# Glu gates ahead of a deferred row scaling, and the first tile's taps copied inside SBUF

### What is the reference?

```python
h = layer_norm(x) * (1.0 + sc1[:, None]) + sh1[:, None]
proj = h @ w_in[l]
a_val, a_gate, u_pool, gate_a, gate_b = jnp.split(
    proj, [COL_A_VAL, COL_A_GATE, COL_POOL, COL_GATE_A], axis=-1)

ya = a_val * jax.nn.sigmoid(a_gate)                  # the glu, 512 channels
ya = causal_dwconv(ya, w_dw_a[l], b_dw_a[l])         # 31 taps
ya = jax.nn.silu(layer_norm(ya, ln_a_g[l], ln_a_b[l]))
ya = ya @ w_pw_a[l]

pooled = causal_multiscale_pool(u_pool)              # windows 2, 4, 8, 16
yb = jnp.einsum("bsgc,gcd->bsgd", pooled, w_pool[l]).reshape(bsz, s, D_MODEL)
yb = yb * pool_scale[l]

merged = jax.nn.sigmoid(gate_a) * ya + jax.nn.sigmoid(gate_b) * yb
mix = merged @ w_out[l]
x = layer_norm(ALPHA * x + g1[:, None] * mix, ln1_g[l], ln1_b[l])
...
h = layer_norm(x) * (1.0 + sc2[:, None]) + sh2[:, None]
up = causal_dwconv(h @ w_up[l], w_dw_f[l], b_dw_f[l])
v, gt = jnp.split(up, 2, axis=-1)
f = (jax.nn.gelu(gt) * v) @ w_down[l]
x = layer_norm(ALPHA * x + g2[:, None] * f, ln2_g[l], ln2_b[l])
```

### What was edited?

From tile 2 on VectorE gates the first two glu blocks and only then scales the last 128 rows of the tile before (`mix_apply` of row block 3, until now the last step of that earlier tile's loop); their statistics follow after the third glu block. SyncE's queue stores these rows, and loads the next rows into row buffers 2 and 3, between the tap loads instead of ahead of them. In the first tile the taps are copied from `glu` to `taps` inside SBUF, half by SyncE's queue and half by ScalarE's; nothing of that tile goes to the device buffer but its last 16 columns, for the second tile. `glu` is padded by 16 zero columns for it, and the order of channels and phases within a shift is exchanged (in the weights too), which makes the store of a glu block phase by phase.

```diff
-    glu = at("glu", o_gs, [P, 4, 2, HB], BF16)
+    glu = at("glu", o_gs, [P, 4, 2, PAD + HB], BF16)
...
         def load_taps(it, c):
-            if it == 0 and c == 0:
-                e.wait_ge(q_zero.sem, 16)
-                e.wait_ge(*t_mod.at(3, 0))
-            if it > 0:
-                e.wait_ge(*t_conv.at(it - 1, c))
-            e.wait_ge(q_glu[c].sem, 16 * (it + 1))
+            if it == 0:
+                if c == 0:
+                    e.wait_ge(*p_set.at(0, 0))
+                    e.wait_ge(*t_mod.at(3, 0))
+                e.wait_ge(*v_glu.at(0, c))
+                for j in range(4):
+                    e.dma_start(out=taps[32 * j:32 * j + 16, 8 * c:8 * c + 8, :],
+                                in_=glu[:, c, 0, 4 - j:272 - j]).then_inc(q_tap[c].sem, 16)
+                return
+            e.wait_ge(*t_conv.at(it - 1, c))
+            if it == 1 and c == 0:
+                e.wait_ge(q_tail.sem, 16)
+            e.wait_ge(q_glu[c].sem, 16 * it)
             for j in range(4):
                 x0 = it * HB + PAD - 12 - j
                 e.dma_start(out=taps[32 * j:32 * j + 32, 8 * c:8 * c + 8, :],
-                            in_=glu_d[2 * c * P:(2 * c + 2) * P, x0:x0 + 268].rearrange("(g p) t -> p g t", g=8)).then_inc(
+                            in_=glu_d[2 * c * P:(2 * c + 2) * P, x0:x0 + 268].rearrange("(p g) t -> p g t", g=8)).then_inc(
                     q_tap[c].sem, 16)
...
-        e.wait_ge(*p_set.at(0, 1))
-        e.dma_start(out=glu_d[:, 0:PAD].rearrange("(c p) t -> p c t", p=P), in_=zeros[:, :, :]).then_inc(q_zero.sem, 16)
...
             for c in range(4):
                 load_taps(it, c)
+                if it > 1 and c == 0:
+                    store_x1(it - 2, 3)
+                    load_front(it + 1, 2)
+                if it > 1 and c == 1:
+                    load_front(it + 1, 3)
...
                 store_x1(it - 1, 2)
                 load_front(it + 2, 1)
-                store_x1(it - 1, 3)
-                load_front(it + 2, 2)
-                load_front(it + 2, 3)
...
         def store_glu(it, c):
+            if it == 0 and c == 0:
+                e.wait_ge(*t_mod.at(3, 0))
             e.wait_ge(*v_glu.at(it, c))
+            if it == 0:
+                for j in range(4):
+                    e.dma_start(out=taps[32 * j + 16:32 * j + 32, 8 * c:8 * c + 8, :],
+                                in_=glu[:, c, 1, 4 - j:272 - j]).then_inc(q_tap[c].sem, 16)
+                return
             e.dma_start(out=glu_d[2 * c * P:(2 * c + 2) * P, PAD + it * HB:PAD + (it + 1) * HB].rearrange(
-                "(p w) t -> p w t", w=2), in_=glu[:, c, :, :]).then_inc(
+                "(w p) t -> p w t", w=2), in_=glu[:, c, :, PAD:PAD + HB]).then_inc(
                 q_glu[c].sem, 16)
+
+        def store_tail():
+
+            e.dma_start(out=glu_d[:, HB:HB + PAD].rearrange("(c p) t -> p c t", p=P),
+                        in_=glu[:, :, :, HB:HB + PAD].rearrange("p c w t -> p (c w) t")).then_inc(q_tail.sem, 16)
...
             gate_glu(it, 0)
+            gate_glu(it, 1)
             if it > 1:
-                mix_stats(it - 2, 3)
-            gate_glu(it, 1)
+                mix_apply(it - 2, 3)
...
             gate_glu(it, 2)
+            if it > 1:
+                mix_stats(it - 2, 3)
             if 1 < it < last:
                 front_stats(ahead, 0)
...
-                if it > 0 and j in (1, 3, 5, 7):
+                if it > 0 and j in (1, 3, 5, 7) and (j < 7 or it == last):
                     mix_apply(it - 1, j // 2)
```

More of the change, by code:

```diff
@@ L143, in build_nc @@
     hT = [at("hT0", o_h0, [P, KC, T], BF16), at("hT1", o_h1, [P, KC, T], BF16)]
-    o_gs, o_r, o_y = take(4096), take(17280), take(8192)
-    glu = at("glu", o_gs, [P, 4, 2, HB], BF16)
+    o_gs, o_r, o_y = take(4352), take(17280), take(8192)
+    glu = at("glu", o_gs, [P, 4, 2, PAD + HB], BF16)
     zT = at("zT", o_gs, [P, 4, T], BF16)
@@ L179, in build_nc @@
     identf = at("identf", o_s, [P, NTAB])
-    zeros = at("zeros", o_w, [P, 8, PAD], BF16)
     g1b = at("g1b", o_ln1, [P, D])
@@ L201, in build_nc @@
     q_x2 = [sig("q_x2_%d" % i, 16) for i in range(2)]
-    q_zero = sig("q_zero", 16)
+    q_tail = sig("q_tail", 16)
     q_glu = [sig("q_glu%d" % c, 16) for c in range(4)]
@@ L241, in u_col, with taps_landed @@
         return cols[:, base + j * 44 + ch:base + j * 44 + ch + 1]
+    def taps_landed(it):
+        return 128 + 64 * it
     def k_front(it):
@@ L377, in sync_program @@
                     if s == 0:
-                        e.wait_ge(q_tap[3].sem, 64 * (it + 1))
+                        e.wait_ge(q_tap[3].sem, taps_landed(it))
                     load_res(it - 1, s)
@@ L591, in conv @@
             e.wait_ge(*free[b])
-            e.wait_ge(q_tap[c].sem, 64 * (it + 1))
+            e.wait_ge(q_tap[c].sem, taps_landed(it))
             for h in range(2):
@@ L864, in conv_out @@
                 if c == 0:
+                    e.wait_ge(q_tail.sem, 16)
                     for k in range(4):
-                        e.wait_ge(q_glu[k].sem, 16)
+                        e.wait_ge(q_tap[k].sem, taps_landed(0))
                 if c > 1:
@@ L920, in scalar_program @@
             store_glu(it, 3)
+            if it == 0:
+                store_tail()
             for g in range(1, 4):
@@ L1101, in gate_glu @@
             e.wait_ge(*a_sig.at(it, c))
-            e.tensor_tensor(out=glu[:, c, :, :], in0=by_phase(ps[:, b, :]), in1=by_phase(sc[:, sig_slot[c], :]),
+            e.tensor_tensor(out=glu[:, c, :, PAD:PAD + HB], in0=by_phase(ps[:, b, :]), in1=by_phase(sc[:, sig_slot[c], :]),
                             op=ALU.mult)._wait_ge(*t_a1.at(it, 2 * c)).then_inc(v_glu.sem, 1)
@@ L1376, in squares @@
                     for k in range(4):
-                        e.wait_ge(q_glu[k].sem, 16 * (it + 1))
+                        e.wait_ge(q_glu[k].sem, 16 * it)
                 e.tensor_tensor(out=squared(it, c), in0=here, in1=here, op=ALU.mult)._wait_ge(
                     *a_conv.at(it, 2 * c + 1)).then_inc(p_sq.sem, 1)
-        e.memset(zeros[:, :, :], 0.0).then_inc(p_set.sem, 1)
+        e.memset(glu[:, :, :, 0:PAD], 0.0).then_inc(p_set.sem, 1)
         e.memset(eps_t[:, :], EPS).then_inc(p_set.sem, 1)
@@ L1413, in gpsimd_program @@
                     for c in range(4):
-                        e.wait_ge(q_tap[c].sem, 64)
+                        e.wait_ge(q_tap[c].sem, taps_landed(0))
                     load_in(8)
@@ L1548, in _prep_shared @@
     lagged[1:CONV_K + 1] = w_dw_a[0][::-1]
-    table = np.zeros((4, 16, 2, 4, 32, 2), f)
+    table = np.zeros((4, 2, 16, 4, 32, 2), f)
     for j in range(4):
@@ L1554, in _prep_shared @@
                     d = 2 * (4 * q + j) + w_out_ - w_in_
-                    table[j, :, w_in_, q, :, w_out_] = lagged[d + 1].reshape(32, 16).T
+                    table[j, w_in_, :, q, :, w_out_] = lagged[d + 1].reshape(32, 16).T
     def chunk_cols(wm, n):
@@ L1565, in _prep_shared @@
         order += [12 + j, 20 + j]
-    win = np.ascontiguousarray(np.concatenate([chunk_cols(w_in[0], n) for n in order], axis=1))
+    by_group = np.arange(P).reshape(8, 16).T.ravel()
+    w_mix = w_in[0].copy()
+    w_mix[:, :8 * P] = w_in[0][:, :8 * P].reshape(D, 8, P)[:, :, by_group].reshape(D, 8 * P)
+    win = np.ascontiguousarray(np.concatenate([chunk_cols(w_mix, n) for n in order], axis=1))
     wout = np.ascontiguousarray(w_out[0].reshape(KC, P, D).transpose(1, 0, 2).reshape(P, KC * D))
@@ L1579, in _prep_shared @@
     lnv = np.ascontiguousarray(np.stack([ln1_g[0], ln1_b[0], ln2_g[0], ln2_b[0]], axis=0))
-    ident = np.concatenate([np.eye(P, dtype=f), np.tile(np.kron(np.eye(16, dtype=f), np.ones((2, 2), f)), (4, 1)),
+    ident = np.concatenate([np.eye(P, dtype=f), np.tile(np.kron(np.eye(16, dtype=f), np.ones((1, 2), f)), (8, 1)),
                             table.reshape(P, 2 * P)], axis=1)
```

### What did one profiled run look like?

One profiled execution on the slowest core, in us unless ns is written; L12 is line 12 of the kernel. 1 busy time (PEld: TensorE's weight loads), 2 busy tenths in 40 slices (PEclk: granted clock), 3 DMA queues, 4 the chain that ended last, 5 costly groups with the idle time before them and its releaser, 6 DMA issues.

```text
span 1641.9 us, 24843 instructions; the slowest of 8 cores (1632.4 to 1641.9 us)
## 1 busy us (share of the span) xinstructions
PE 1569.2 (96%) x8554; PEld 740.3 (45%) x8698; DVE 1235.8 (75%) x1775; ACT 864.2 (53%) x1655; POOL 573.5 (35%) x772
## 2 busy tenths in 40 slices
PE   2888899999999999999999999999999999999997
PEld 1434445454545444444444444444444444444443
DVE  2154787878778785898699698697796886985986
ACT  2365628282737364637637357275375374473650
POOL 1141444434343434427215234044053152241340
PEclk9999999999999999999999999999999999999999
DMA  9997656767675756998622212222112221122101
GB/s 177 160 188 191 166 155 131 181 129 179 132 178 126 178 128 157 220 193 204 193 90 91 64 60 83 77 77 71 72 70 71 90 90 52 64 90 65 65 1 64
DMA packets 128812, 196.04 MB, mean 119 GB/s; under 512 B 40112, under 2 KB 81328, under 8 KB 127152
## 3 DMA queue, kind: packets, MB, share of 16 engines
q1 hardware_dynamic: 107152, 151.71, 31.6%
q0 software_dynamic: 12832, 38.54, 15.2%
q10 hardware_dynamic: 8704, 4.20, 0.9%
HBM read 180.47 MB, written 56.14 MB: 144 GB/s over the span
## 4 chain that ended last, share of the span: by engine, by line
PE 76%; DMA 9%; DVE 6%; ACT 3%; issue 2%; SPq 2%; POOL 1%; DVEq 0%; ACTq 0%; POOLq 0%
PE ps L757 32%; PE ps L771 18%; PE ps L584 16%; PE ps L665 5%; PE ps L642 3%; DMA sb_xs<-x 2%; DMA glu<-sb_glu 2%; DMA sb_ada_b<-wada 2%; SPq L327 1%; DMA sb_win<-win 1%; DMA sb_taps<-glu 1%; ACT sb_xb L821 1%; DVE sb_xr L1060 1%; DVE sb_st L1035 1%; PE ps L651 1%
## 5 line engine op out<-in xcount | busy, mean ns | idle before, releaser
L757 PE MATMUL ps<-sb_hT,sb_wup 128*128 128x512 bf16 x2760 | 609.0, 380 | 3.0
L757 PEld LDWEIGHTS ps<-sb_hT,sb_wup 128*128 128x128 bf16 x2816 | 276.0, 98 | 334.5 <-issue 8.8
L584 PE MATMUL ps<-sb_hT,sb_win 128*128 128x512 bf16 x1752 | 396.1, 381 | 8.6 <-DMA sb_win<-win 2.5
L771 PE MATMUL ps<-sb_wdn,sb_gT 128*128 128x512 bf16 x1379 | 303.8, 379 | 2.1 <-POOL sb_gT L1474 0.6
L584 PEld LDWEIGHTS ps<-sb_hT,sb_win 128*128 128x128 bf16 x1792 | 174.3, 98 | 219.0 <-issue 10.4
L1474 POOL TENSOR_TENSOR sb_gT<-sb_yg,sb_sc 128x512 bf16<-128x512 f32 x176 | 224.1, 1275 | 46.5 <-ACT sb_yg L985 46.5
L771 PEld LDWEIGHTS ps<-sb_wdn,sb_gT 128*128 128x128 bf16 x1408 | 137.8, 98 | 166.8 <-issue 1.0
L1463 POOL TENSOR_TENSOR sb_mg<-sb_sc 128x512 bf16<-128x512 f32 x64 | 104.7, 1637 | 260.2 <-DVE sb_sc L1112 260.1
L999 ACT ACTIVATE sb_yg<-ps,sb_cols 128x512 f32<-128x512 f32 x176 | 137.7, 782 | 65.1 <-PE ps L757 64.8
L999 ACT ACTIVATE sb_sc<-ps,sb_cols 128x512 f32<-128x512 f32 x176 | 136.0, 773 | 42.0 <-PE ps L757 30.4
L1279 DVE SCALAR_TENSOR_TENSOR sb_sc<-ps,sb_cols,sb_sc 128x511 f32<-128x511 f32 x176 | 130.9, 744 | 27.4 <-ACT sb_stash L1002 26.4
(11 more groups left out here) (123 smaller groups left out, 1614.7 us busy)
## 6 DMA issues: line engine op xcount, KB each, us to landing
sb_xr<-x SPq DMA_DIRECT2D x64, 512.0 KB, 5.8
sb_xs<-x SPq DMA_DIRECT2D x60, 512.0 KB, 4.0
sb_taps<-glu SPq DMA_DIRECT2D x128, 134.0 KB, 5.6
x<-sb_xr SPq DMA_DIRECT2D x32, 512.0 KB, 3.4
out<-sb_xs SPq DMA_DIRECT2D x31, 512.0 KB, 2.6
wsc<-wff POOLq DMA_DIRECT2D x21, 512.0 KB, 6.7
sb_win<-win POOLq DMA_DIRECT2D x14, 512.0 KB, 34.3
sb_wup<-wsc SPq DMA_DIRECT2D x14, 512.0 KB, 12.8
```

Source lines behind the costliest of these rows:

```text
L584: mm = e.matmul(ps[:, b, :], lhsT=win[:, k, kc, :], rhs=hT[it % 2][:, kc, :], start=(kc == 0), stop=(kc == KC - 1))
L757: mm = e.matmul(ps[:, b, :], lhsT=wup[n][:, w, kc, :], rhs=hT[0][:, kc, :], start=(kc == 0), stop=(kc == KC - 1))
L771: mm = e.matmul(ps[:, b, :], lhsT=gT[:, n, s * P:(s + 1) * P], rhs=wdn[:, n, h * 512:(h + 1) * 512], start=(n == 0), stop=(n == NFF - 1))
```

### How long did it take before?

| | before |
|---|---|
| time, median of 3 | 1650.67 us (1645.69 to 1758.8) |
| profiled execution | 1643.45 us, span 1641.9 us |
| TensorE busy | 1569.2 us, 96% of the span |
| VectorE busy | 1235.8 us, 75% |
| ScalarE busy | 864.2 us, 53% |
| GpSimd busy | 573.5 us, 35% |
| TensorE busy from 75 to 105 us | 24.20 of 30 us, DMA engines busy 92% |
| TensorE busy from 360 to 440 us (one middle tile) | 79.10 of 80 us, DMA engines busy 68% |

### Faster or slower?

The kernel now needs 1.1% more time.

The changed kernel took 1664.87 us (median of 5 runs) against 1647.19 us of the kernel before beside it. The ratio is 1.0107, with a 95% interval of 1.0087 to 1.0127: some 18 us slower. Every ratio in this document leaves out the runs that fell in a slow, disturbed state of the chip (here one of the five of each kernel), while the medians count them.

What follows compares the result with a forecast made beforehand. The prediction took TensorE's matmuls to bound the middle tiles and transfers the first. Its terms, -5 - 2 + 2.5 = -4.5 us from 1650.67 us, gave 1646 us, with a range of 1637 to 1658 us.

Steps and rivals of the forecast that it cites:

- The bounds: Whole kernel: TensorE sets the time in the middle tiles (about 79 of every 80 us are matmuls), transfers in the first.
- First tile, -5 us, of which 3 to 6 survive: First tile: one copy inside SBUF replaces the device-memory round trip; -5 us, of which -3 to -6 should survive.
- the prediction's 4 and 2 us: First tile: weight loads start earlier by about 4 us their queue had free, plus some 2 us for 0.5 MB unwritten.
- Earlier gates, -2 us: Tiles 2 to 6: first glu gate up 3.6 us; the last convolution block's 0.40 us tap wait returned, -2 us in all.
- Later rows, 0 to 1 us a tile: Tiles 2 to 6: rows stored and loaded about 2 us later, costing 0 to 1 us a tile, +2 to +3 us in all.
- The slip of the pooling and the sums behind it: Tiles 2 to 6: pooling and presums slip behind the statistics; counted within the 0 to 1 us a tile.
- The way to the other side: Row loads 4 us late, statistics hold pooling, TensorE waits 3.5 us in five tiles, first tile gives nothing: 1668 us; no own chance.

### Why was the prediction wrong?

The main cause of the measured outcome is the place of the row store and the row loads in SyncE's queue, among the tap loads. With that order alone put back the kernel took 1639.48 us, 0.22% less than before by the ratio; as changed it took 1664.87 us, 1.07% more.

- **The bounds.** The prediction said that TensorE's matmuls bound the middle tiles and transfers the first. Both held before the change. In the changed kernel the middle tiles have a new bound, a chain of a row store (5.44 us), a row load (9.59 us), statistics and normalisation, which ends after TensorE is ready.
- **First tile, -5 us, of which 3 to 6 survive.** This held, at its lower edge. With the first tile's copy alone, and both orders of the row work as before, the ratio was 0.998, or 3 us; the mean span of the eight cores fell by 4.7 us and that of the slowest by 2.5 us. TensorE's wait for the taps went from 6.2 to 1.2 us. The weight load behind them started 6.2 us earlier, as the prediction's 4 and 2 us said, though it showed no row for either. The metric takes the slowest core: in that run's trace it waited 6.6 us for the second tile's taps, against 3.8 us before.
- **Earlier gates, -2 us.** Nothing of it could be measured: with and without the early gates the ratio was 0.9978 and 0.998, and the mean span of the cores 1632.3 and 1632.0 us. The first gate did move up within the tile by the 3.6 us forecast, but TensorE had only 0.40 us of waiting there to give back on core 2 in the tile read, and none in the same tile on core 4.
- **Later rows, 0 to 1 us a tile. This is the step that failed.** The prediction let the scaled rows be stored and the next rows loaded about 2 us later, and counted nothing more. It cost 5.5 us a tile on the core of the trace. Counted from the first sigmoid of the tile, the store was issued 1.9 us later, as forecast, but the load of the last row block 3.8 us later, and its statistics began 8.3 us later. Two things were left out. The load into a row buffer waits until the store out of that buffer has landed. And both now travel beside tap loads: the store took 5.44 us to land and not 3.4 us, the load 9.59 us and not 4.9 us. From the end of the scaling to the statistics it became 16.2 us, from 8.8 us.
- **What one wait costs.** TensorE's idle time ahead of the transposes of such a tile is 3.45 us, more than the prediction allowed for the whole tile. Where the granted clock fell to 0.67 and 0.84 the matmuls behind it were slower too: 29 transposes took 3.27 us (all 32 took 1.96 us before) and the output projection 8.42 us for 32 matmuls (6.85 us for 31). No term stood for that. The slip of the pooling and the sums behind it, which the prediction did name, cost less: TensorE's waits for those sums grew from 2.8 to 6.4 us over the whole kernel.
- **The way to the other side.** The prediction also wrote down a bad case: row loads behind the first taps, late statistics, TensorE waiting 3.5 us in each of five tiles, 1668 us. Most of its path came true, and its 3.5 us is the idle time measured in one tile. But it had the rows 4 us late, where the statistics came 8.3 us late, and TensorE held up by the pooling, where the larger wait was for the normalised rows. That its total lies near the measured 1664.87 us is in part luck: it gave the first tile no gain, where the middle began 7.4 us earlier, and a tile 3.5 us, where it lost 5.5 us. The prediction left this case outside its range and gave no reason. The slack could have been read from the trace of before. The row load was issued at 397.39 us, landed in 4.9 us, and its statistics began at 402.64 us, so less than half a microsecond was free there. Behind the statistics TensorE had 4.5 us more: 13.8 us passed until the transposes, where 9.3 us sufficed in the changed kernel. The statistics' delay of 8.3 us less those 4.5 us is close to the 3.45 us for which TensorE stood idle.

The rival explanation, that the later scaling makes the rows late, fell in both directions. With the scaling late and the queue in its old order the loss was gone (1639.48 us). With the scaling early and the queue in its new order the kernel took 1690.01 us, ratio 1.0266. How much of the loss is waiting for an issue and how much is slower landing was not separated for the whole kernel. With the load of the last row block moved ahead of the second glu block's taps the kernel took 1651.14 us, ratio 1.0049, and in the tile read that load landed in at most 5.8 us. Why the copy's gain differs so much between cores stays open; the longest wait for the second tile's taps was 1.1 to 5.7 us on the cores looked at, and 1.1 to 3.8 us before.

The Trainium skill, page "DMA: Bandwidth & Descriptors", section "Issuing engines are not separate DMA queues", says that transfers issued by ScalarE, SyncE or GpSimd run on the same 16 DMA engines and interleave, whichever engine started them. The times here fit that, for transfers that SyncE alone issued: the load of row block 3 took 9.59 us with tap loads issued just ahead of and behind it, and at most 5.8 us in the same kind of tile with them held back.

### What carries over to other kernels?

An instruction queue that issues transfers is an order like any other: before a transfer is put behind others, sum the chain that it belongs to (store, landing, load, landing, use) with the landing times of a busy stretch, and compare it with the time at which its user starts now. Where the user starts without idle time, the distance between issue and use less the landing time is the slack at that step; add what is free further down, up to the engine that sets the time. And move one thing at a time: here VectorE's new order alone was worth nothing, SyncE's new order alone cost 2.9% (1.0266 against 0.998), and both together 1.3%, so that each would have been misjudged from the sum.

### What did the runs show of the hardware?

- **Scaling beside GpSimd.** The second pass of the last block's scaling took 2.17 us at the end of the earlier tile, beside GpSimd's adds, and 1.28 us at its new place, where GpSimd was idle. With VectorE's order alone put back it took 2.17 us again. GpSimd's add beside it took 2.24 us, where others took 1.27 us. The move freed nearly 1 us of VectorE in each tile, which bought nothing that could be measured (1632.3 us mean span of the cores with the move, 1632.0 us without).
- **Issuing copies.** In the first tile, four copies inside SBUF held ScalarE's queue for 2.8 to 4.5 us, where one glu store had held it for 0.5 us. Its next activations, the pooling inputs, came some 3 to 5 us later (core 4 of the changed kernel against core 2 of the kernel before).
